# Roots from squares of the 512 tokens' x, keys and attention weights multiplied in two parts one pair of slots later, and a reordered end

## The chip, the cores and the metric

One Trainium2 chip, all 8 cores, one program on each. Every core computes 64 of the 512 output tokens and reads all of the weights for itself; no core waits for another. The time is that of the slowest core, in device microseconds (us).

The engines of a core: TensorE (PE: matmuls; PEld: the load of its stationary operand), VectorE (DVE), ScalarE (ACT), GpSimd (POOL), SyncE (SP, which here only issues DMAs). Each works through its own instructions in order, and they wait for each other on semaphores.

## The reference

One layer of a decoder trunk on x of 512 tokens by 1024, in float32, cut to what matters:

```python
xn = rmsnorm(x, mix_norm_g)                 # x * rsqrt(mean(x*x) + eps) * g
p = xn @ w_in                               # 4 mixers' inputs and 4 x 1024 gates
ya = mlstm(aq, ak, av, ao, ai, af)          # weights over earlier tokens, times v; rmsnorm per head
yb = bb * causal_dwconv(bc * bx)
yc = mamba2_mixer(cz, cxbc, cdt)
yd = stick_breaking_attention(sq, sk, sv)   # weights over earlier tokens, times v
g = sigmoid(gates)
x = x + sum_i(g_i * (y_i @ w_lift_i)) @ w_out
x = x + (silu(conv(a)) * conv(b)) @ w_down  # a, b = rmsnorm(x) @ w_up
out = rmsnorm(x)
```

## The kernel before

A core works on its own 64 tokens and on the 512 tokens that end with them (`x_win`, feature by token, 8 tiles of 128 features; `x_keys`, the same x token by feature, 4 blocks of 128 tokens, in the tile `keys`). All weights come as one stream of 170 units of 128x1024 float32 (512 KB each) in a fixed order (`ORDER`), issued by SP into a ring of slots. A slot's unit may be loaded when what lay in it before is used; `ring_slots()` deals the slots out.

**Parts.** TensorE multiplies float32 as such in several passes (the trace records such a matmul twice). For most products the kernel instead splits each operand in two parts that TensorE takes in one pass (type fp32r): ACT copies the unit to `w_hi` (`hi_until(n)`), DVE subtracts that from the unit to get `w_lo` (`lo_until(n)`), and TensorE adds three products, hi x hi, hi x lo and lo x hi. There are five places for parts, so ACT can be at most five split units ahead of TensorE. Units in `WHOLE` are multiplied unsplit.

**Slots of the program.** The mixer half runs in 15 slots, s = 0 to 14, each written out by hand on every engine. In slot s TensorE does `batch(s)` (four units, 64 to 70 tokens by 512 columns, 24 matmuls) and, while s < 7, `window(s + 1)` (one unit by all 512 tokens, 24 matmuls). Small products stand between them. Some batches are turned round: ACT copies the result out of PSUM (`rows_put`, tile `rows_tok`), and TensorE transposes it (`turned{b}`) at the start of the next slot. Batch 11 is one of these; its transposes stand ahead of `batch(12)`.

**Roots.** The products use x without its norm, and the results are scaled by rsqrt(mean(x*x)) per token. Before, these come from three places: `sq_o` (own tokens), and `sq_k` (squares of the four key blocks on ACT, `r_key`), from which DVE builds `r_diag` and TensorE spreads it (`key_roots`, L608) to `r_win`, by which DVE scales every window (L1393). `window(2)` needs the bank of `window(0)`, so it waits for that scaling.

**Weights times x.** `weighted_x(k, x, weights)` (L664) multiplies the attention weights, 264 columns (4 heads by 66 tokens), with the scaled `keys`, for feature tile k, over the four key blocks, in float32. x is "a" (mLSTM, weights `ea`, slots 11 and 12, four tiles each) or "d" (stick-breaking, weights `d_w`, after slot 14, eight tiles). ACT moves each result to `z` (L1062), and `values` multiplies `z` with four units of the value weights (slot 13 for "a").

**The end.** The last hidden columns (`hidden(UPS - 1)`) are multiplied in float32 with the last two units (L944); then come the sum with the residual, the squares, the root, and `y_out`, which is stored in two halves.

## Time and profile before

| what | value |
|---|---|
| median of 3 runs | 379.04 us (378.81 to 382.16) |
| the profiled execution's own time | 378.78 us |
| its span on the slowest core, core 1 | 377.0 us |
| spans of the 8 cores | 373.9 to 377.0 us |
| busy: TensorE, DVE, ACT, POOL | 358.4, 256.9, 235.1, 2.5 us |
| read from memory | 94.86 MB, 252 GB/s over the span |

The span runs from the core's first to its last instruction; 1.8 us of the execution's time lie outside it. All rows below are of core 1 unless they say otherwise.

### The profile page before, as it was taken

The numbers are of one execution on the slowest core, as the hardware profiler recorded it, in microseconds if no ns is written. First come the engines' busy times: TensorE is split into PE (matmuls) and PEld (weight loads), VectorE is DVE, ScalarE is ACT, GpSimd is POOL, SyncE is SP. The second block draws the span as 40 slices with busy tenths as digits, with TensorE's granted clock in tenths as the row PEclk, the third lists the DMA queues.
The fourth block names the chain that finished last, engine by engine and source line by source line (L and its number), as shares of the span: only waits on it lengthen the run. The fifth ranks groups of instructions, "written<-read, shape, count | busy, mean of one in ns | idle before, by whom it ended". The sixth has DMA issues, their size and how long they took to land. (4 is left out here: it accounts for less than half of the span.)

```text
span 377.0 us, 4805 instructions; the slowest of 8 cores (373.9 to 377.0 us)
## 1 busy us (share of the span) xinstructions
PE 358.4 (95%) x1733; PEld 239.5 (64%) x1733; DVE 256.9 (68%) x417; ACT 235.1 (62%) x358; POOL 2.5 (1%) x8
## 2 busy tenths in 40 slices
PE   8999699999999999999899999999999999999993
PEld 6657377767767878967677776844444555655550
DVE  1765598879969656568575331268457899898883
ACT  3766866976896255483755453132359988877852
POOL 0000000000000000000000000000010000000000
PEclk9999889999999999999999999999999999999998
DMA  7999949678638468807999998899999999999901
GB/s 185 299 315 341 326 136 303 215 219 231 214 96 243 165 223 229 277 0 208 309 336 340 336 295 288 239 322 309 329 306 245 292 328 321 344 328 306 323 6 28
DMA packets 26679, 95.70 MB, mean 254 GB/s; under 512 B 3022, under 2 KB 3294, under 8 KB 26656
## 3 DMA queue, kind: packets, MB, share of 16 engines
q1 hardware_dynamic: 26224, 94.46, 79.4%
q0 software_dynamic: 288, 0.81, 1.0%
q8 instruction: 14, 0.23, 0.3%
q10 hardware_dynamic: 144, 0.14, 0.1%
q14 instruction: 9, 0.07, 0.1%
HBM read 94.86 MB, written 0.26 MB: 252 GB/s over the span
## 5 line engine op out<-in xcount | busy, mean ns | idle before, releaser
L1326 DVE TENSOR_TENSOR w_lo<-raw,w_hi 128x1024 fp32r<-128x1024 f32 x63 | 75.3, 1220 | 26.1 <-ACT w_hi L982 26.1
L982 ACT ACTIVATE w_hi<-raw 128x1024 fp32r<-128x1024 f32 x63 | 64.7, 1051 | 21.7 <-DMA raw<-w_stream 9.3
L599 PE MATMUL ps_O<-w_hi,xo_hi 128*66 128x512 f32 (+1 forms) x120 | 47.7, 398 | 0.3 <-DVE w_lo L1326 0.3
L599 PE MATMUL ps_O<-w_lo,xo_hi 128*66 128x512 f32 (+1 forms) x120 | 47.1, 393 | 0.0
L599 PE MATMUL ps_O<-w_hi,xo_lo 128*66 128x512 f32 (+1 forms) x120 | 47.1, 392 | 0.0
L643 PE MATMUL ps_P<-xn_hi,w_hi 128*128 128x512 f32 x64 | 27.0, 423 | 3.9 <-DVE w_lo L1326 2.0
L1326 DVE TENSOR_TENSOR w_lo<-raw_more,w_hi 128x1024 fp32r<-128x1024 f32 x22 | 26.4, 1220 | 4.8 <-ACT w_hi L982 4.7
L643 PE MATMUL ps_P<-xn_hi,w_lo 128*128 128x512 f32 x64 | 26.1, 408 | 0.0
L643 PE MATMUL ps_P<-xn_lo,w_hi 128*128 128x512 f32 x64 | 26.0, 406 | 0.0
L599 PE MATMUL ps_P<-w_hi,x_hi 128*66 128x512 f32 x56 | 23.8, 424 | 0.8 <-issue 0.7
L599 PEld LDWEIGHTS ps_O<-w_lo,xo_hi 128*66 128x66 f32 (+1 forms) x120 | 16.4, 137 | 11.2
L599 PEld LDWEIGHTS ps_O<-w_hi,xo_hi 128*66 128x66 f32 (+1 forms) x120 | 16.4, 137 | 10.7 <-DVE w_lo L1326 0.8
L982 ACT ACTIVATE w_hi<-raw_more 128x1024 fp32r<-128x1024 f32 x22 | 22.6, 1053 | 0.7 <-PE ps_O L599 0.7
L599 PEld LDWEIGHTS ps_O<-w_hi,xo_lo 128*66 128x66 f32 (+1 forms) x120 | 16.4, 137 | 10.1
L599 PE MATMUL ps_P<-w_lo,x_hi 128*66 128x512 f32 x56 | 22.1, 394 | 0.0
L599 PE MATMUL ps_P<-w_hi,x_lo 128*66 128x512 f32 x56 | 22.0, 393 | 0.0
L1331 DVE SCALAR_TENSOR_TENSOR f_cv<-ps_O,vec,f_cv 128x64 f32<-128x64 f32 x88 | 18.9, 277 | 2.5 <-ACT f_cv L1266 2.1
L1266 ACT ACTIVATE f_cv<-ps_O,vec 128x64 f32<-128x64 f32 x44 | 14.2, 403 | 8.7 <-PE ps_O L872 8.6
L643 PEld LDWEIGHTS ps_P<-xn_hi,w_hi 128*128 128x128 f32 x64 | 12.7, 198 | 8.5 <-DVE vr L1393 2.4
L933 PE MATMUL ps_M<-down_hi,h_parts 128*128 128x512 f32 x36 | 17.6, 488 | 0.0
L956 ACT ACT_TABLE_LOAD x13 | 16.7, 1283 | 1.4 <-PEq L1874 1.2
L664 PE MATMUL ps_P<-ea,keys 128*128 128x264 f32 x64 | 14.8, 387 | 0.9 <-ACT z L1062 0.9
(331 smaller groups left out, 687.8 us busy)
## 6 DMA issues: line engine op xcount, KB each, us to landing
raw<-w_stream SPq DMA_DIRECT2D x80, 512.0 KB, 7.3
raw_more<-w_stream SPq DMA_DIRECT2D x46, 512.0 KB, 12.4
raw_ssm<-w_stream SPq DMA_DIRECT2D x10, 512.0 KB, 12.6
raw_mid<-w_stream SPq DMA_DIRECT2D x8, 512.0 KB, 6.4
raw_late<-w_stream SPq DMA_DIRECT2D x8, 512.0 KB, 9.2
raw_last<-w_stream SPq DMA_DIRECT2D x7, 512.0 KB, 12.2
xw<-x_win SPq DMA_DIRECT2D x4, 512.0 KB, 9.8
raw_early<-w_stream SPq DMA_DIRECT2D x4, 512.0 KB, 18.7
```

The lines of the kernel that those rows point to most:

```text
L599: ins = pe.matmul(ps[0:x.shape[-1], :], x[:, k0 + k, :], w[:, c], start=(first and k == 0 and q == 0), stop=(last and k == 1 and q == 2))
L643: ins = pe.matmul(ps[:, :], w[:, c], x[:, k, :], start=(k == 0 and q == 0), stop=(k == KD - 1 and q == 2))
L664: ins = pe.matmul(ps[:, 0:SC], keys[:, j, k * P:k * P + P], weights[:, :, j * OWN:j * OWN + OWN] if x == "a" else weights[:, j, :], start= ...
L933: ins = pe.matmul(ps[:, :], h_parts[:, f, :], w[:, e * T:e * T + T], start=(f == 0 and q == 0), stop=False, skip_group_check=True)
L956: act.preload_act_table_set(name)
L982: act.activation(parts_of(u)[0], place, ACT.Copy).then_inc(S["hi_made"], 1)
L1266: act.activation(f_cv[:, t % 2, n, :], ps_of(f"up_turn{t}")[:, n * OWN + HALO:(n + 1) * OWN], ACT.Identity, bias=tap_of(t, n, 3), scale=ta ...
L1326: dve.tensor_tensor(parts_of(u)[1], raw_of(u)[0], parts_of(u)[0].bitcast(F32), ALU.subtract)\
L1331: return dve.scalar_tensor_tensor(out=out, in0=x, scalar=w, in1=out, op0=ALU.mult, op1=ALU.add)
```

## The change

- **Roots.** ACT squares `x_win` itself (`x_squares`, four pieces of 128x1024, between the splits of the first units), DVE adds the eight feature tiles (`add_squares`), one float32 matmul ahead of `batch(1)` sums and spreads them (`square_sums`), ACT makes `r_win` from it, and six matmuls of one column between the second and third unit of `batch(1)` (`turn_roots`) turn it into `r_tok` and `r_key`. `sq_o`, `sq_k`, `r_diag` and their products go. ACT stands after the root until DVE has copied the turned ones.
- **Loads.** The four loads of `keys` move from behind the tenth unit to ahead of unit `("win", 6)`, behind a wait for the square sums. `consts` is issued after the unit of window 1, not before it.
- **Keys and attention weights.** The copies that scaled `keys` in slots 3 and 4 go. ACT makes `keys_hi` (two blocks in slot 11, two in 12) and `a_hi` (slot 12), DVE `keys_lo` (slots 12 and 13) and `a_lo` (slot 13). The "a" products move from slots 11 and 12 to 13 and 14, each with three fp32r matmuls for one float32 matmul; `values` of "a" moves to the end of slot 14, and its units in the stream with it. The "d" products are done in parts too (`dw_hi`, `dw_lo`).
- **Room.** `keys_hi` lies on four of the eight slots `raw_more` of the weight ring, which are therefore free only when the last "d" product is done (`d_z`).
- **The end.** Own taps of the last hidden columns ahead of the split of the ones before, the product with the final gain ahead of the root, and the scaling of the two output halves shared by DVE and ACT. The loads of the final gain and of the residual copy move from POOL to the end of SP's list, that of `x_own_tok` ahead.

```diff
@@ ring_slots()
-    last.update({RING + r: (PAST_SCORES, 0) for r in range(EXTRA)})
+    last.update({RING + r: (LATE_FROM if r >= EXTRA - KEY_ROOM else PAST_SCORES, 0) for r in range(EXTRA)})
@@ TensorE
             for q, u in enumerate(batch_units(b)):
+                if b == 1 and q == 2:
+                    turn_roots()
 ...
+            hi, lo = weights
             for j in range(NB):
-                ins = pe.matmul(ps[:, 0:SC], keys[:, j, k * P:k * P + P], weights[:, :, j * OWN:j * OWN + OWN] if x == "a" else weights[:, j, :],
-                                start=(j == 0), stop=(j == NB - 1))
+                for q, (key, w) in enumerate(((keys_hi, hi), (keys_hi, lo), (keys_lo, hi))):
+                    ins = pe.matmul(ps[:, 0:SC], key[:, j, k * P:k * P + P],
 ...
+            if s == 1:
+                square_sums()
             batch(s)
-            if s == 1:
-                key_roots()
 ...
-                pe.wait_ge(S["keys_scaled"], NB)
-            if s in (11, 12):
-                for k in range(4 * (s - 11), 4 * (s - 11) + 4):
-                    weighted_x(k, "a", ea)
-
             if s == 13:
+                pe.wait_ge(S["keys_split"], NB)
+                pe.wait_ge(S["heads_split"], 1)
+            if s in (13, 14):
+                for k in range(4 * (s - 13), 4 * (s - 13) + 4):
+                    weighted_x(k, "a", (a_hi, a_lo))
@@ ScalarE
+            if s in (11, 12):
+                for j in (2 * s - 22, 2 * s - 21):
+                    act.wait_ge(S["keys_loaded"], 16 * NB)
+                    act.activation(keys_hi[:, j, :], keys[:, j, :], ACT.Copy, scale=r_key[:, j:j + 1])\
+                        .then_inc(S["keys_hi_made"], 1)
+            if s == 12:
+                act.wait_ge(S["a_den_in"], NB - 1)
+                act.wait_ge(S["d_suffix"], NB)
+                act.activation(a_hi[:], ea[:], ACT.Copy).then_inc(S["heads_hi_made"], 1)
@@ VectorE
+            if s in (12, 13):
+                for j in (2 * s - 24, 2 * s - 23):
+                    dve.wait_ge(S["keys_hi_made"], j + 1)
+                    dve.scalar_tensor_tensor(out=keys_lo[:, j, :], in0=keys[:, j, :], scalar=r_key[:, j:j + 1],
+                                             in1=keys_hi[:, j, :].bitcast(F32), op0=ALU.mult, op1=ALU.subtract)\
+                        .then_inc(S["keys_split"], 1)
+            if s == 13:
+                dve.wait_ge(S["heads_hi_made"], 1)
+                dve.tensor_tensor(a_lo[:], ea[:], a_hi[:].bitcast(F32), ALU.subtract).then_inc(S["heads_split"], 1)
```

**TensorE from batch 11 to the turn of its rows.** Before, the last matmuls of batch 11, the sum of the denominators (L836), two products of weights with keys, and the transposes of batch 11:

```order
L599 MATMUL ps_O<-w_hi,xo_lo 66x512
L599 MATMUL ps_O<-w_lo,xo_hi 66x512
L836 MATMUL ps_M<-rs_a,cst 128x264
L664 MATMUL ps_P<-ea,keys 128x264 x16
L705 MATMUL ps_O<-cst,rows_tok 128x66 x4
L599 MATMUL ps_O<-w_hi,xo_hi 66x512
```

and now, with L861 the sum and L738 the transposes:

```order
L615 MATMUL ps_O<-w_hi,xo_lo 66x512
L615 MATMUL ps_O<-w_lo,xo_hi 66x512
L861 MATMUL ps_M<-rs_a,cst 128x264
L738 MATMUL ps_O<-cst,rows_tok 128x66 x4
L615 MATMUL ps_O<-w_hi,xo_hi 66x512
```

The products have gone from between the two; the transposes follow batch 11 directly.

**ACT from the exponential of the stick-breaking weights (end of slot 10) into slot 12.** Before:

```order
L1187 ACTIVATE d_w<-d_w 128x1056
L982 ACTIVATE w_hi<-raw 128x1024 x2
L982 ACTIVATE w_hi<-raw_more 128x1024
L1042 ACTIVATE rows_tok<-ps_O,r_tok 66x512
L1062 ACTIVATE z<-ps_P,vec 128x264
L982 ACTIVATE w_hi<-raw_more 128x1024
L1062 ACTIVATE z<-ps_P,vec 128x264 x3
L956 ACT_TABLE_LOAD
L1100 ACTIVATE ao<-ps_O 128x264
L982 ACTIVATE w_hi<-raw_more 128x1024 x3
```

and now:

```order
L1208 ACTIVATE d_w<-d_w 128x1056
L1126 ACTIVATE keys_hi<-keys,r_key 128x1024 x2
L1011 ACTIVATE w_hi<-raw 128x1024 x2
L1011 ACTIVATE w_hi<-raw_more 128x1024
L1061 ACTIVATE rows_tok<-ps_O,r_tok 66x512
L1011 ACTIVATE w_hi<-raw_more 128x1024
L985 ACT_TABLE_LOAD
L1119 ACTIVATE ao<-ps_O 128x264
L1126 ACTIVATE keys_hi<-keys,r_key 128x1024 x2
L1131 ACTIVATE a_hi<-ea 128x1056
L1011 ACTIVATE w_hi<-raw_more 128x1024 x2
```

Two copies of key blocks now stand ahead of the copy of batch 11's rows (`rows_tok`), and two more with `a_hi` ahead of the next splits.

**DVE in slots 12 and 13, now** (`rs_a` are the denominators, L1673 their reciprocal; before, the same rows stand there without `keys_lo` and `a_lo`):

```order
L1356 TENSOR_TENSOR w_lo<-raw_more,w_hi 128x1024
L1497 SCALAR_TENSOR_TENSOR keys_lo<-keys,r_key,keys_hi 128x1024 x2
L1356 TENSOR_TENSOR w_lo<-raw_more,w_hi 128x1024 x2
L1356 TENSOR_TENSOR w_lo<-raw_query,w_hi 128x1024
L1519 TENSOR_TENSOR y_lo<-yb,y_hi 128x132
L1669 SCALAR_TENSOR_TENSOR rs_a<-ps_M,en_bc 128x264
L1671 TENSOR_TENSOR rs_a<-rs_a,ps_M 128x264
L1673 RECIPROCAL rs_a<-rs_a 128x264
L1356 TENSOR_TENSOR w_lo<-raw_query,w_hi 128x1024
L1497 SCALAR_TENSOR_TENSOR keys_lo<-keys,r_key,keys_hi 128x1024 x2
L1502 TENSOR_TENSOR a_lo<-ea,a_hi 128x1056
```

`a_lo`, on which the first "a" product waits, is the last of this row.

## Rows read from the trace of the kernel before

**Rows 1.** Windows of core 1: length, busy time (and instructions) of each engine, clock, DMA share, GB/s.

```profile
40.00:50.00 10.00, 6.49 (x15) 4.58 (x16) 8.41 (x15) 9.26 (x14) 0.00 (x0) 0.69 0.77 263
```

**Rows 2.** Timeline of TensorE: start, length, engine, line, what, [idle before <-releaser].

```profile
28.64 0.50 PE L643 MATMUL ps_P<-xn_hi,w_hi 128*128 128x512 f32 x1 [1.26 <-DVE w_lo L1326]
...
41.95 1.10 PE L608 MATMUL ps_M<-r_diag,cst 128*128 128x512 f32 x2 [2.04 <-DVE r_diag L1379]
44.61 0.80 PE L643 MATMUL ps_P<-xn_hi,w_hi 128*128 128x512 f32 x1 [1.56 <-DVE vr L1393]
45.20 0.63 PE L643 MATMUL ps_P<-xn_hi,w_lo 128*128 128x512 f32 x1
...
53.01 0.39 PE L599 MATMUL ps_O<-w_hi,xo_hi 128*66 128x512 f32 x1
```

**Rows 3.** Timeline of ACT at the end of slot 0.

```profile
41.99 1.28 ACT L956 ACT_TABLE_LOAD   x1
43.28 0.68 ACT L989 ACTIVATE gate<-ps_O,r_tok 66x512 f32<-66x512 f32 x1
```

**Rows 4.** The page's costliest groups: busy us, mean ns | idle before, releaser.

```profile
L1326 DVE TENSOR_TENSOR w_lo<-raw,w_hi 128x1024 fp32r<-128x1024 f32 x63 | 75.3, 1220 | 26.1 <-ACT w_hi L982 26.1
L982 ACT ACTIVATE w_hi<-raw 128x1024 fp32r<-128x1024 f32 x63 | 64.7, 1051 | 21.7 <-DMA raw<-w_stream 9.3
```

**Rows 5.** Timeline of DVE in slot 1: the taps.

```profile
45.44 4.55 DVE L1331 SCALAR_TENSOR_TENSOR xs<-vr,vec,xs 128x511 f32<-128x511 f32 x6 [0.29 <-ACT xs L1048]
```

**Rows 6.** Groups by line, TensorE, columns as in rows 4: weights times keys.

```profile
L664 PE MATMUL ps_P<-ea,keys 128*128 128x264 f32 x64 | 14.8, 387 | 0.9 <-ACT z L1062 0.9
L664 PE MATMUL ps_P<-d_w,keys 128*128 128x264 f32 x64 | 14.7, 388 | 0.9 <-ACT z L1062 0.9
```

**Rows 7.** Timeline of TensorE, two matmuls in parts next to each other.

```profile
157.80 0.28 PE L816 MATMUL ps_M<-qp_lo,xn_hi 128*128 128x264 f32 x1
157.92 0.28 PE L816 MATMUL ps_M<-qp_hi,xn_lo 128*128 128x264 f32 x1
```

**Rows 8.** Timeline of TensorE from slot 11 to the first lift.

```profile
175.90 3.72 PE L664 MATMUL ps_P<-ea,keys 128*128 128x264 f32 x16
180.57 3.83 PE L664 MATMUL ps_P<-ea,keys 128*128 128x264 f32 x16 [0.95 <-ACT z L1062]
184.24 0.41 PE L705 MATMUL ps_O<-cst,rows_tok 66*128 66x66 f32 x4
...
230.96 0.59 PE L599 MATMUL ps_P<-w_hi,y_hi 128*66 128x512 f32 x1
```

**Rows 9.** Timeline of ACT in slots 10 to 12.

```profile
175.66 1.08 ACT L1187 ACTIVATE d_w<-d_w 128x1056 f32<-128x1056 f32 x1 [7.10 <-DVE d_w L1618]
...
179.49 0.67 ACT L1042 ACTIVATE rows_tok<-ps_O,r_tok 66x512 f32<-66x512 f32 x1
```

**Rows 10.** Timeline of ACT in slot 3: two key blocks scaled.

```profile
67.35 2.18 ACT L1109 ACTIVATE keys<-keys,r_key 128x1024 f32<-128x1024 f32 x2
```

**Rows 11.** Timeline of DVE: three pieces of slots 9 to 12.

```profile
163.74 1.26 DVE L1602 SCALAR_TENSOR_TENSOR d_sp<-d_s,d_w 128x1056 f32<-128x1056 f32 x1 [5.66 <-ACT d_w L1183]
...
181.13 0.87 DVE L1334 SCALAR_TENSOR_TENSOR yc<-zs,vec,rs_c 128x66 f32<-128x66 f32 x4
...
192.27 1.80 DVE L1631 RECIPROCAL rs_a<-rs_a 128x264 f32<-128x264 f32 x1
```

**Rows 12.** Windows of core 4, columns as in rows 1.

```profile
96.00:100.00 4.00, 4.00 (x12) 3.13 (x11) 3.97 (x6) 3.94 (x6) 0.00 (x0) 0.57 0.63 163
```

**Rows 13.** Waits of SP's queue: total us, times, longest.

```profile
SPq L549 <- PE ps_P L664: 13.6, 1, 13.6
```

**Rows 14.** The end on ACT.

```profile
363.20 0.31 ACT L1275 ACTIVATE h_parts<-h 128x128 fp32r<-128x128 f32 x1 [2.33 <-DVE h L1718]
363.41 1.27 ACT L1266 ACTIVATE f_cv<-ps_O,vec 128x64 f32<-128x64 f32 x4
```

**Rows 15.** The chain that ended last: start, us, what.

```profile
372.88 0.74 DVE y_out L1766
```

More of the change, by code:

```diff
@@ L98, in slot_units @@
         return [u for q in range(4) for u in (batch_units(s)[q], ("qk", q))]
-    return batch_units(s) + ([("win", s + 1)] if s + 1 < WINDOWS else []) + ([("value", n) for n in range(4)] if s == 13 else [])
+    return batch_units(s) + ([("win", s + 1)] if s + 1 < WINDOWS else []) + ([("value", n) for n in range(4)] if s == 14 else [])
 def up_units(t):
@@ L306, in build @@
     r_tok = m.put("r_tok", [P, 2])
-    r_key = m.put("r_key", [P, 2, NB])
+    r_key = m.put("r_key", [P, NB])
     OWN_ROOM = m.at
@@ L385, in build @@
     g = Map(FEAT)
-    x_own_tok = g.put("x_own_tok", [OWN, D])
+    g.at += 4 * D
     x1 = g.put("x1", [OWN, D])
@@ L549, in _ @@
             sp.dma_start(dst, w_stream[n]).then_inc(sem, 16)
+        sp.wait_ge(*read("out0"))
+        sp.wait_ge(*read("out1"))
+        sp.dma_start(x1_res[OUT:P, :], x1[HALO:OWN, :]).then_inc(S["res_loaded"], 16)
+        sp.dma_start(final_bc[:], final).then_inc(S["final_loaded"], 16)
         for e in range(2):
-            sp.wait_ge(S["y_made"], e + 1)
+            sp.wait_ge(S["y_high" if e else "y_low"], 1)
             sp.dma_start(out_tok[:, e * T:e * T + T], y_out[:, e * T:e * T + T]).then_inc(S["out_stored"], 16)
@@ L601, in rows_of, with square_sums, turn_roots @@
             ins.then_inc(S["split_used"], 1)
-        def key_roots():
+        def square_sums():
             ps = take("n1")
-            pe.wait_ge(S["n1_diag"], 1)
-            pe.matmul(ps[:, :], ones, r_diag[:, :], start=True, stop=True).then_inc(S["n1_sum"], 1)
+            pe.wait_ge(S["cst_loaded"], 16)
+            pe.wait_ge(S["n1_acc"], 4)
+            pe.matmul(ps[:, :], ones, sq_w[:, 0, :], start=True, stop=True).then_inc(S["n1_sum"], 1)
+        def turn_roots():
+            ps = take("r_turn")
+            pe.wait_ge(S["n1_rstd"], 1)
+            for j in range(NB):
+                pe.matmul(ps[:, j:j + 1], r_win[0:1, j * P:j * P + P], one[0:1], start=True, stop=True)
+            pe.matmul(ps[0:REACH, NB:NB + 1], r_win[0:1, T - REACH:T], one[0:1], start=True, stop=True)
+            pe.matmul(ps[0:OWN, NB + 1:NB + 2], r_win[0:1, T - OWN:T], one[0:1], start=True, stop=True)\
+                .then_inc(S["r_turned"], 1)
         def d_query(i):
@@ L850, in _ @@
                 window(s + 1)
-        ps = take("a_sum")
-        pe.wait_ge(S["a_sq"], 1)
-        pe.matmul(ps[:, 0:SC], ones, sq_a[:].rearrange("p h t -> p (h t)"), start=True, stop=True).then_inc(S["a_sum"], 1)
-        pe.wait_ge(S["d_w_made"], 1)
+        pe.wait_ge(S["heads_split"], 2)
         for k in range(KD):
-            weighted_x(k, "d", d_w)
+            if k == 3:
+                ps = take("a_sum")
+                pe.wait_ge(S["a_sq"], 1)
+                pe.matmul(ps[:, 0:SC], ones, sq_a[:].rearrange("p h t -> p (h t)"), start=True, stop=True)\
+                    .then_inc(S["a_sum"], 1)
+            weighted_x(k, "d", (dw_hi, dw_lo))
         lift(0)
@@ L1187, in _ @@
                 act.activation(d_w[:], d_w[:], ACT.Exp).then_inc(S["d_exp"], 1)
-            if s in (11, 12):
-                for k in range(4 * (s - 11), 4 * (s - 11) + 4):
+            if s in (13, 14):
+                for k in range(4 * (s - 13), 4 * (s - 13) + 4):
                     z_put(k)
@@ L1762, in _ @@
         dve.wait_ge(S["n3_rstd"], 1)
[L1763 to L1767 removed]
+        dve.wait_ge(S["x2_gained"], 1)
+        dve.tensor_scalar(y_out[:, 0:T], x2_lo[:, 0:T], st[0:OUT, 7:8], None, op0=ALU.mult).then_inc(S["y_low"], 1)
     ctx.close()
```

174 lines of the change are left out of this document (86 added, 88 removed).

## The prediction

> **What bounds the kernel now.** I read the windows of ten microseconds first. TensorE is busy nearly everywhere, so what counts is where it stands still, and the worst window is 40 to 50 us: 6.49 us busy, at a mean clock of 0.69 [rows 1]. TensorE's timeline shows why: it stops at 39.91 (41.95 less 2.04), does the float32 matmul that spreads the roots, stops again, starts `window(2)` at 44.61 and then works at half pace, a matmul every 0.43 us, until about 50.3; batch 2 begins at 53.01 [rows 2]. Behind slot 10 the order of ACT and DVE matters, so I read their timelines beside TensorE's there. ACT waits for the stream 9.3 us in all of its main group of splits [rows 4]; weights that come late are no large part. The end is a short chain from the last hidden columns to the store [rows 14, 15]. I sum against the profiled execution, 378.78 us, which is 0.26 us under the median of 379.04.
>
> **The early stretch.** What goes: both waits and the spreading matmul. What comes on TensorE: one float32 matmul of 128x512 ahead of batch 1 (its like, two records, took 1.10 from start to end [rows 2]; I take 0.9 in the stream) and six one-column matmuls, for which I take 0.7 (no row of this shape; bounds 0.3 to 1.1, the latter as if it were the big one). The load of `consts` no longer stands ahead of window 1's unit, so the wait of 1.26 at 28.64 goes [rows 2]. The squares (4 on ACT, 1.06 each by the split of the same 1024 columns, and 4.3 us of sums on DVE [rows 4]) lie beside batch 0 and window 1; the added splits then fall due 0.3 later at batch 0's last unit. So batch 1 would end at 39.9 - 1.3 + 0.3 + 0.9 + 0.7 = 40.5; I take 40.3.
>
> But a new wait stands behind it. The roots are turned in the middle of batch 1, done at 37.4; DVE copies them by 37.9; and ACT, which stands until then, must still load a table (1.28), make gate 0 (0.68) [rows 3], and split window 2's unit (1.05 on ACT, 1.22 on DVE [rows 4]): 37.9 + 4.2 = 42.1. The explicit split ahead of the gate is gone from the code. So `window(2)` starts at 42.1, not 44.61. At full clock its 24 matmuls take 24 x 0.232 = 5.6, and batch 2 begins at 47.7 to 47.9 rather than 53.01: **-5.1**. DVE must then do the six taps (4.55 [rows 5]) and four splits by 51.3 (42.1 + 4.55 + 4 x 1.16), and TensorE wants the last at 51.9: it holds by half a microsecond. In slots 3 and 4 ACT loses the scaling of the keys (2.18 for two [rows 10]), so later slots follow. The four key loads go in where the stream has air; no cost.
>
> **The late stretch, in the time of before** (all of it comes 5.1 earlier). A tile of float32 products is 8 records; 16 records take 3.72 [rows 8], so 1.85 a tile. In parts a tile is 12 matmuls 0.12 apart [rows 7], 1.46. Sixteen tiles: -6.2; the float32 rate holds for all, the rate in parts is that of the same shape in the score products. Two waits of 0.9 for `z` [rows 6] go as well, one of 0.55 comes between the "a" tiles and `values`. With no new wait that is about -7.
>
> Two waits come. **First, the turn of batch 11.** It ends at 175.5; before, four tiles of products (175.90 to 184.24 [rows 8]) lay between it and its transposes, now nothing does. ACT starts the exponential at 175.66, having stood 7.10 for DVE [rows 9], then does two key blocks (2.18 [rows 10]), three splits (3.1 [rows 4]) and only then the rows (0.67): 176.65 + 2.18 + 3.05 + 0.6 = 182.4. Even without the key blocks it was 180.1 [rows 9]. TensorE, ready at 176.0, waits 6.4. Batch 12 runs from 182.7 to 188.3.
>
> **Second, the parts for "a".** DVE gets its splits from ACT at 179.8, 180.8 and 181.8 and is through them at 183.4; `yc` (0.87 [rows 11]), `d_w` (0.4) and one split take it to 185.8. Then come two key blocks (1.26 for 1056 columns [rows 11], so 2.5) to 188.3; three splits that ACT hands over only at 189.2, 190.2 and 191.2 (after its table, `ao`, two more key blocks and `a_hi`: 183.4 + 1.3 + 0.3 + 2.2 + 1.0 + 1.0), to 192.7; the denominators with the reciprocal (2.7, of it 1.80 [rows 11]) to 195.6; one split to 196.8; two key blocks to 199.3; `a_lo` to 200.5. TensorE finishes batch 13 at 194.6 at the earliest and waits to 200.5. From there: four tiles 5.9, batch 14 5.6, four tiles 5.9, the wait of 0.55, `values` 7.0, eight tiles 11.7, one sum 0.45: 237.5, against 230.96 for the first lift before [rows 8]. **+6.5**: 7 saved, some 12 waited, 1 lost in batch 13 for splits that come late.
>
> **The weight stream.** Four ring slots are shut until the last "d" product. SP already stood 13.6 us for that product before [rows 13]; now four more units stand behind it. The stream idles some 8 us there and falls behind by about what TensorE does. I put it at 0; bounds 0 to 4 x 1.6 = 6.4 if the weights' lead at the end is used up.
>
> **The end.** The own taps started at 363.41, held by a part that itself waited 2.33 for the hidden columns before [rows 14]. Now they come first and DVE's last taps, after one more split, start about 1.0 sooner. The final gain is multiplied beside the squares; after the root one scaling on each engine (0.4 and 0.6) stands in place of two of 0.74 [rows 15] in a row: 0.6. Together **-1.6** (bounds -0.5 to -2.2). The two loads moved to SP's end land before the last matmuls are over; if not, each 1 us late is 1 us.
>
> **The clock.** On core 1 the two waits ended at 44.61, and 13 matmuls followed 0.43 instead of 0.23 apart: 2.7 us. The mildest fall that a row shows is a mean clock of 0.57 over four microseconds: 4 x 0.43 = 1.7 [rows 12]. The early wait of now (40.3 to 42.1) is shorter than the two together, so 0 to 2.7. After the first late wait a fall costs nothing, since the second wait takes it up. After the second, 0 to 2.7. I take 1.7 at each of the two places, nearest to the shorter waits: **+3.4**. The Trainium skill ("TensorE: Matmul & The Clock Gate", section "Why this matters for your kernels") wants no idle gaps between bursts of matmuls, else TensorE drops to half rate; by it a change that trades 7 us of matmuls for 12 us of standing would come out slower than its idle time alone tells. The half rate at 45.20 agrees; with no fall at all the sum is 3.4 lower, with the dear one twice 2.0 higher.
>
> **Sum.** 378.8 - 5.1 + 6.5 + 0 - 1.6 = 378.6 with no fall of the clock, and + 3.4 = **382.0 us**.
>
> **Rivals.**
> - *The parts are ready in time* (my queues of ACT and DVE are too long, since both have idle time in the trace: DVE 26.1 us behind ACT's splits [rows 4]). Then the late stretch is -7: 378.8 - 5.1 - 7 - 1.6 = 365.1, 366.8 with one fall. Against it: the sums above hold no idle time in DVE between 185.8 and 200.5 worth 2 us, and ACT's start at 175.66 is that of the trace. The Trainium skill ("Perfetto Trace Analysis", section "Identifying Performance Opportunities") says to improve the most-contended engine; by that TensorE's shorter products would come off the time in full. Chance 0.06.
> - *Only one of the two waits bites*, the second being short since the splits come sooner or batch 12 is slow: 382.0 - 6 - 1.7 = 374.3. What speaks for it is that my row of DVE's work is a sum of a dozen pieces, each of which could start sooner; against it, that ACT hands over three of the splits only from 189.2 on. Chance 0.12.
> - *Slower: the clock.* The standing of 6.4 and then 6 us drops TensorE to 1.2 GHz, and the fall after the parts arrive catches the "a" tiles at 0.24 apart. It decides from the point where two falls cost 2.7 each: 378.6 + 5.4 = 384.0, and with the stream's lead gone, up to 4 more, or a slowed batch 13 that outlasts the second wait, 386. For it: all that core 1 shows after a wait over 2 us is the dear fall. Chance 0.28.
> - *The early gain fails:* the new chain through ACT is as long as the old one and the clock falls as before, so -1 instead of -3.4: 384.4. Chance 0.06.
>
> The forecast has the rest, 0.48, from 378.6 (no fall) to 384.
>
> **The numbers.** A run of this kernel tells a difference of about 1% from none, so 375.2 to 382.8 is "same". Below it: the first rival and most of the second, 0.15. Above it: the third and fourth, 0.34, less 0.03 of the third that ends under it, and 0.08 of the forecast's own spread: 0.39. Same: 0.46. The range leaves out the first rival and the worst of the third: 373.5 to 386.5.
>
> **What would show it.** `window(2)` starting at about 42.1, with TensorE idle about 2 us before it, and batch 2 near 48. TensorE idle about 6 us between batch 11 and its transposes, near 171 to 177, released by ACT's `rows_tok`; and again ahead of the first product with `a_hi`, released by `a_lo`. A tile of products at 1.46. The last matmuls about 1 us sooner behind the last taps. The forecast is wrong if the second wait is under 3 us, if TensorE waits for weights after the "d" products, or if the clock stays at 2.4 GHz throughout.

## The result, and the profile after

| | before | changed |
|---|---|---|
| timings | 378.54 to 382.16 us, median 378.81 | 384.51 and 386.30 us |
| ratio, with 95% interval | 1 | **1.0163**, 1.0115 to 1.0211 |
| profiled execution's own time | 378.78 us | 386.30 us |
| its span, slowest core | 377.0 us (core 1) | 384.5 us (core 6) |
| median span of the eight cores | 375.9 us | 380.6 us |
| busy on the slowest core: TensorE, DVE, ACT | 358.4, 256.9, 235.1 us | 359.3, 264.9, 236.2 us |

The change makes the kernel 1.6% slower, by two timings. In its three others, 396.8 to 415.4 us, the cores of one die or of both ran some per cent longer at a lower clock, as happens to most kernels here now and then, and such timings are left out here and below.

The forecast was 382.0 us, 0.8% slower. The table follows the work through the program, by the starts on TensorE in the two traces: core 1 in both, and the median of the eight cores.

| start of | before, core 1 | changed, core 1 | before, median | changed, median |
|---|---|---|---|---|
| `window(2)` | 44.6 | 42.4 | 44.1 | 42.2 |
| batch 2 | 53.0 | 48.0 | 52.2 | 47.8 |
| batch 11 | 169.9 | 165.6 | 169.4 | 165.1 |
| batch 12 | 184.5 | 178.5 | 184.0 | 178.0 |
| batch 13 | 196.9 | 185.4 | 196.5 | 185.8 |
| batch 14 | 209.7 | 204.5 | 209.3 | 203.7 |
| first lift | 231.0 | 236.8 | 229.9 | 236.1 |
| end of the last instruction | 377.0 | 381.3 | 375.9 | 380.6 |

Up to batch 14 the changed kernel is ahead. Between batch 13 and the first lift it loses 17 us on core 1, of which some 14 are the "a" products, which in the kernel before stood between batches 11 and 13 and so explain no loss. What the late part costs in all is the change of the lead from batch 11 to the first lift: 4.3 ahead to 5.8 behind, 10.1 us.

The spans first. Core 1, on which the prediction worked, is 3.2 us shorter than core 6, on which the time is read:

```profile
core 1: 381.3 us, clock 0.975
...
core 6: 384.5 us, clock 0.971
```

**The early stretch**, core 1. The windows of the changed kernel (columns as in [rows 1]):

```profile
40.00:50.00 10.00, 8.23 (x36) 5.80 (x35) 8.79 (x10) 7.88 (x10) 0.00 (x0) 1.00 0.20 68
170.00:180.00 10.00, 3.69 (x16) 2.25 (x15) 6.13 (x12) 8.58 (x9) 0.00 (x0) 0.72 1.01 295
...
190.00:200.00 10.00, 5.32 (x24) 4.68 (x23) 9.25 (x9) 3.22 (x6) 0.00 (x0) 0.75 1.01 342
```

The window that was the worst, 40 to 50 us, has gone from 6.49 us busy at a clock of 0.69 [rows 1] to 8.23 at 1.00. The two worst are now 170 to 180 and 190 to 200. TensorE's timeline in the first of these places answers to [rows 2]:

```profile
42.44 0.47 PE L673 MATMUL ps_P<-xn_hi,w_hi 128*128 128x512 f32 x1 [1.77 <-DVE w_lo L1356]
42.75 0.40 PE L673 MATMUL ps_P<-xn_hi,w_lo 128*128 128x512 f32 x1
42.98 0.40 PE L673 MATMUL ps_P<-xn_lo,w_hi 128*128 128x512 f32 x1
...
48.05 0.41 PE L615 MATMUL ps_O<-w_hi,xo_hi 128*66 128x512 f32 x1
```

One wait of 1.77 us stands where two stood, and the matmuls behind it are 0.23 apart, not 0.43. The wait ends with DVE's `w_lo`, and what holds that up is on ACT, as [rows 3] let one expect: it stands for the copy of the turned roots, loads the table, makes the gate, and only then splits window 2's unit:

```profile
38.11 1.28 ACT L985 ACT_TABLE_LOAD   x1 [2.88 <-DVE r_key L1454]
39.41 0.68 ACT L1018 ACTIVATE gate<-ps_O,r_tok 66x512 f32<-66x512 f32 x1
39.99 1.04 ACT L1011 ACTIVATE w_hi<-raw 128x1024 fp32r<-128x1024 f32 x1
```

**The late stretch**, core 1, TensorE. These rows answer to [rows 8]; "issue" in the second wait means that the profile shows no semaphore for it:

```profile
178.12 0.68 PE L738 MATMUL ps_O<-cst,rows_tok 66*128 66x66 f32 x4 [6.32 <-ACT rows_tok L1061]
...
195.74 0.56 PE L696 MATMUL ps_P<-a_hi,keys_hi 128*128 128x264 f32 x1 [4.68 <-issue]
...
216.95 1.97 PE L707 MATMUL ps_M<-z,raw 128*128 128x66 f32 x16 [0.77 <-ACT z L1081]
...
236.84 0.43 PE L615 MATMUL ps_P<-w_hi,y_hi 128*66 128x512 f32 x1
```

Both late waits of the forecast are there. ACT ahead of the first, where [rows 9] had the exponential, three splits and the rows in a row:

```profile
171.40 1.08 ACT L1208 ACTIVATE d_w<-d_w 128x1056 f32<-128x1056 f32 x1 [7.10 <-DVE d_w L1660]
172.39 2.17 ACT L1126 ACTIVATE keys_hi<-keys,r_key 128x1024 fp32r<-128x1024 f32 x2
174.47 1.99 ACT L1011 ACTIVATE w_hi<-raw 128x1024 fp32r<-128x1024 f32 x2
176.36 1.04 ACT L1011 ACTIVATE w_hi<-raw_more 128x1024 fp32r<-128x1024 f32 x1
177.31 0.67 ACT L1061 ACTIVATE rows_tok<-ps_O,r_tok 66x512 f32<-66x512 f32 x1
```

DVE ahead of the second. `a_lo` ends at 195.64, TensorE starts at 195.74, which names the releaser that the row on TensorE leaves open:

```profile
189.20 1.80 DVE L1673 RECIPROCAL rs_a<-rs_a 128x264 f32<-128x264 f32 x1
190.92 1.16 DVE L1356 TENSOR_TENSOR w_lo<-raw_query,w_hi 128x1024 fp32r<-128x1024 f32 x1
192.00 2.47 DVE L1497 SCALAR_TENSOR_TENSOR keys_lo<-keys,r_key,keys_hi 128x1024 fp32r<-128x1024 f32 x2
194.39 1.25 DVE L1502 TENSOR_TENSOR a_lo<-ea,a_hi 128x1056 fp32r<-128x1056 f32 x1
```

**The end of core 6**, ACT, shows where its 3.2 us over core 1 went. It waits for the last units, and TensorE waits for it:

```profile
364.61 1.06 ACT L1011 ACTIVATE w_hi<-raw_more 128x1024 fp32r<-128x1024 f32 x1 [0.70 <-DMA raw_more<-w_stream]
366.35 1.06 ACT L1011 ACTIVATE w_hi<-raw_last 128x1024 fp32r<-128x1024 f32 x1 [0.68 <-DMA raw_last<-w_stream]
367.31 0.67 ACT L1284 ACTIVATE up_tok<-ps_P,st 66x512 f32<-66x512 f32 x1
```

TensorE of core 6 there:

```profile
368.03 0.46 PE L901 MATMUL ps_O<-cst,up_tok 66*128 66x66 f32 x4 [1.76 <-ACT up_tok L1284]
...
369.01 0.63 PE L962 MATMUL ps_M<-down_hi,h_parts 128*128 128x512 f32 x1
```

1.76 us of standing, and then eight matmuls 0.43 apart for 0.23, another 1.6. From the first lift to the end core 6 takes 147.9 us, core 7, which has one late weight (ACT waits 0.61 us), 145.1, and the six others 144.4 to 144.5.

### The profile page after: what moved, and what is told of

Its sections match the earlier page's. It is cut to its first block, busy times and chain, and to the rows that moved or that the text cites. A ratio compares the mean times of both kernels' runs of the same rounds, so it can differ in the third digit from the quotient of the medians.

```text
span 384.5 us, 4953 instructions; the slowest of 8 cores (379.0 to 384.5 us)
## 1 busy us (share of the span) xinstructions
PE 359.3 (93%) x1805; PEld 243.2 (63%) x1805; DVE 264.9 (69%) x423; ACT 236.2 (61%) x352; POOL 1.5 (0%) x6
## 4 chain that ended last, share of the span: by engine, by line
PE 74%; DMA 8%; DVE 8%; ACT 7%; issue 2%; SPq 0%; ACTq 0%; DVEq 0%
PE ps_O L615 15%; PE ps_P L615 12%; PE ps_P L673 11%; PE ps_P L604 11%; PE ps_P L696 6%; DMA raw_last<-w_stream 5%; PE ps_M L962 4%; DVE w_lo L1356 3%; DMA xw<-x_win 3%; PE ps_M L707 2%; PE ps_O L707 2%; ACT w_hi L1011 2%; PE ps_P L645 2%; PE ps_P L841 2%; PE ps_M L841 2%
## 5 line engine op out<-in xcount | busy, mean ns | idle before, releaser
L1356 DVE TENSOR_TENSOR w_lo<-raw,w_hi 128x1024 fp32r<-128x1024 f32 x64 | 76.2, 1220 | 27.4 <-ACT w_hi L1011 27.4
L615 PE MATMUL ps_O<-w_hi,xo_hi 128*66 128x512 f32 (+1 forms) x120 | 49.3, 411 | 0.3 <-DVE w_lo L1356 0.3
L615 PE MATMUL ps_O<-w_hi,xo_lo 128*66 128x512 f32 (+1 forms) x120 | 48.1, 401 | 0.0
L615 PE MATMUL ps_O<-w_lo,xo_hi 128*66 128x512 f32 (+1 forms) x120 | 48.1, 401 | 0.0
L1356 DVE TENSOR_TENSOR w_lo<-raw_more,w_hi 128x1024 fp32r<-128x1024 f32 x21 | 25.3, 1218 | 8.6 <-ACT w_hi L1011 8.6
L673 PE MATMUL ps_P<-xn_hi,w_hi 128*128 128x512 f32 x64 | 25.7, 402 | 3.1 <-DVE w_lo L1356 2.4
L1011 ACT ACTIVATE w_hi<-raw_more 128x1024 fp32r<-128x1024 f32 x21 | 21.7, 1050 | 5.9 <-PE ps_P L615 3.8
L673 PE MATMUL ps_P<-xn_lo,w_hi 128*128 128x512 f32 x64 | 25.0, 391 | 0.0
L673 PE MATMUL ps_P<-xn_hi,w_lo 128*128 128x512 f32 x64 | 25.0, 391 | 0.0
L1081 ACT ACTIVATE z<-ps_P,vec 128x264 f32<-128x264 f32 x16 | 7.6, 480 | 25.1 <-PE ps_P L696 25.0
```

The source lines that it names most:

```text
L615: ins = pe.matmul(ps[0:x.shape[-1], :], x[:, k0 + k, :], w[:, c], start=(first and k == 0 and q == 0), stop=(last and k == 1 and q == 2))
L673: ins = pe.matmul(ps[:, :], w[:, c], x[:, k, :], start=(k == 0 and q == 0), stop=(k == KD - 1 and q == 2))
L1011: act.activation(parts_of(u)[0], place, ACT.Copy).then_inc(S["hi_made"], 1)
L1356: dve.tensor_tensor(parts_of(u)[1], raw_of(u)[0], parts_of(u)[0].bitcast(F32), ALU.subtract)\
```

## The experiments

Eleven kernels, one of them run twice. In the tables "lift" is the start of the first lift and "end" the end of the last instruction, both the median of the eight cores of the profiled execution; the ratio is that of the timings to those of the kernel before in the same session.

### The parts of the change apart

The new roots alone: the hunks of the change on roots and key loads; the late products and the end stay those of before, and the scaling of the keys moves:

```diff
-            if s in (3, 4):
-                for q in (2 * s - 6, 2 * s - 5):
-                    act.activation(keys[:, q, :], keys[:, q, :], ACT.Copy, scale=r_key[:, 1, q:q + 1])\
+            if s in (8, 9):
+                for q in (2 * s - 16, 2 * s - 15):
+                    act.wait_ge(S["keys_loaded"], 16 * NB)
+                    act.activation(keys[:, q, :], keys[:, q, :], ACT.Copy, scale=r_key[:, q:q + 1])\
```

> The kernel before with the new roots and the moved loads alone; the products of keys and attention weights stay in float32 in slots 11, 12 and behind 14 as before, and the end stays as it was. The scaling of the keys, which needs the later key loads, stands in slots 8 and 9 in place of 3 and 4. My account of the changed kernel (early stretch worth 5.0 us on core 1, from batch 2 at 53.0 to batch 2 at 48.0) expects all that follows to come 4.5 to 5 us sooner: about 374.0 us against 378.8. The rival, that the weight stream holds the end (its last units land only 7 to 9 us before their use in the kernel before), expects the gain to be used up by the last units: 377 to 379.

With the reordered end beside it (own taps first, gain ahead of the root, output halves shared), run twice:

> The same with the reordered end beside it (own taps first, final gain ahead of the root, the output halves shared by the two engines); the two late loads stay on GpSimd's queue. In the changed kernel the stretch from the first product of the second half to the last matmul took 1.0 us less than before and the root and output some 0.2 less. So this should be 1.2 us under the run with the early part alone, about 372.8. If the end only looks shorter because everything ahead of it is late, it is level with that run.

> The kernel with the new roots and the reordered end alone a second time, since the first time gave one undisturbed timing only, and that with one core 5.6 us longer than the seven others for a fall of the clock between 123 and 132 us. The seven other cores ended at 369.3 to 370.8, so about 372.5 where no core has such a fall: 0.985 of the kernel before. If such a fall on one of eight cores is the rule, the time is again 376 to 378.

The four ring slots shut, and nothing else:

```diff
-    last.update({RING + r: (PAST_SCORES, 0) for r in range(EXTRA)})
+    last.update({RING + r: (LATE_FROM if r >= EXTRA - KEY_ROOM else PAST_SCORES, 0) for r in range(EXTRA)})
...
+            elif RING + EXTRA - KEY_ROOM <= RING_SLOT[n] < RING + EXTRA:
+                sp.wait_ge(S["d_z"], KD)
```

> The kernel before with one thing changed: four of the eight slots of the weight ring that open after the scores open only after the last d product. Nothing is put in them. My prediction put this at 0 with bounds 0 to 6.4 us, since TensorE never waited for a weight. In the changed kernel the weights were some 10 us later at the middle of the program and core 6 waited for them at its end. If the shut slots alone cost the lead, this kernel comes to 380 to 385 us, with its slowest cores waiting for the last units; if the lead is only used up where TensorE also lags, it stays within 0.5 us of 378.8.

| kernel | batch 2 | batch 11 | lift | end | timings, us | ratio |
|---|---|---|---|---|---|---|
| before | 52.2 | 169.4 | 229.9 | 375.9 | medians 378.1 to 380.0 | 1 |
| roots alone | 47.8 | 165.8 | 225.9 | 372.0 | 374.2, 374.6, 376.4 | 0.992 (0.989 to 0.995) |
| roots and end | 47.7 | 165.5 | 225.4 | 370.0 | 377.5 | none |
| the same again | 47.9 | 165.6 | 225.5 | 370.1 | 373.1 to 375.5 | **0.990 (0.988 to 0.992)** |
| slots shut alone | 50.6 | 167.9 | 229.9 | 375.8 | 379.6 to 381.4 | 1.007 (1.004 to 1.009) |
| the whole change | 47.8 | 165.1 | 236.1 | 380.6 | 384.5, 386.3 | 1.016 (1.012 to 1.021) |

The roots alone give 3.9 us on the median core (4.2 by cores 0 to 5 alone; cores 6 and 7 of that execution end at 389). From the first lift to the end a core takes 146.0 us without the reordered end and 144.6 with it, so the end gives 1.4. The rest of the change, with its late products, takes 380.6 - 370.0 = **10.6 us** back. The weights did not hold back what the roots gave, against the rival.

The shut slots alone cost 0.7%. On their own they slow the place in the "d" products, and how is worth seeing, since TensorE never waits for a weight itself. ACT, core 6 of that kernel:

```profile
216.51 1.06 ACT L979 ACTIVATE w_hi<-raw 128x1024 fp32r<-128x1024 f32 x1 [3.45 <-DMA raw<-w_stream]
217.47 0.67 ACT L986 ACTIVATE gate<-ps_O,r_tok 66x512 f32<-66x512 f32 x1
219.56 1.06 ACT L979 ACTIVATE w_hi<-raw 128x1024 fp32r<-128x1024 f32 x1 [1.42 <-DMA raw<-w_stream]
220.52 0.83 ACT L1059 ACTIVATE z<-ps_P,vec 128x264 f32<-128x264 f32 x2
```

TensorE of the same core:

```profile
221.03 12.64 PE L661 MATMUL ps_P<-d_w,keys 128*128 128x264 f32 x48 [2.52 <-ACT z L1059]
```

ACT stands for the weights of a later lift with `z` queued behind the split, and TensorE stands for `z`, 2.52 us where core 1 of before stood 0.90 [rows 6]. Behind it the clock falls too (0.53 from 222 to 224 us): the six tiles take 12.3 us for 10.6. It is not the matter of one core. Six of the eight stand 1.7 to 2.6 us there, where in the kernel before two stand 0.90 and 0.98, and from batch 11 to the lift the median core takes 61.9 us for 60.2. The table's medians are level all the same because this execution was 1.6 us ahead at batch 2, before any of the four slots matters. In the five timings the slowest core was at 377.7 to 379.6 and most others at 374 to 377.

### What the late waits are made of

Filling both waits with matmuls of no use:

```diff
+            if s == 11:
+                fill(26)
             if s == 13:
+                fill(25)
                 pe.wait_ge(S["keys_split"], NB)
```

> The changed kernel, with matmuls of no use in TensorE's two late waits: 26 behind the sum of the denominators and 25 ahead of the first product of keys with the weights for a, so that TensorE hardly stands still; the waits themselves stay. It tells what the clock costs. My prediction: the fall after the first wait costs nothing, since the second wait takes it up; the fall after the second costs what its 24 matmuls at 0.22 apart in place of 0.126 show, 2.3 us. So the time goes from 384.5 to 386 down to about 382.5 (0.6 per cent less than the changed kernel). If the clock is the larger part of the loss, batch 12 at full speed would bring everything 5 us sooner: 380.

Its rows on TensorE, core 0:

```profile
171.99 6.16 PE L696 MATMUL ps_M<-xo_hi 128*70 128x490 f32 x26
178.66 0.44 PE L736 MATMUL ps_O<-cst,rows_tok 66*128 66x66 f32 x4 [0.52 <-ACT rows_tok L1062]
...
190.69 5.74 PE L696 MATMUL ps_M<-xo_hi 128*70 128x490 f32 x25
196.28 0.36 PE L688 MATMUL ps_P<-a_hi,keys_hi 128*128 128x264 f32 x1
196.48 0.29 PE L688 MATMUL ps_P<-a_lo,keys_hi 128*128 128x264 f32 x1
```

The clock stays at 1.00 from 170 to 200 on every core. Batch 12 takes 5.6 us where it took 6.8 to 8.2 in the changed kernel, and yet the first "a" product starts 30.1 us behind the start of batch 11, as it did without the filling (195.74 less 165.6): `a_lo`, which ends at 196.17 here, comes no sooner. On the median core the lift is at 234.4 for 236.1, the end at 378.8 for 380.6, though this execution reached batch 11 0.6 us later. Counted from batch 11 the lift comes after 68.6 us on seven cores (core 1 had a fall of its own, below) and after 70.0 to 71.2, median 70.9, in the changed kernel: **2.4 us** is what the clock costs behind the second wait, and behind the first it costs nothing. The time itself missed its expectation: the one timing, 387.2, is that of core 1.

The rows of batch 11 first in ACT's slot 11:

```diff
+            if s == 11:
+                rows_put(11)
             if s in (11, 12):
                 for j in (2 * s - 22, 2 * s - 21):
```

> The changed kernel with one thing moved: ScalarE copies batch 11's rows first, ahead of the two key blocks and three splits. TensorE then has its transposes about 5 us sooner and the first wait falls from 6.3 to about 1.5 us, but the splits of batch 12 still come from the same queue. My account, that the second wait ends with a_lo at the end of VectorE's queue, expects a_lo at the same time (195.6) and the second wait longer by what the first lost, so no gain at the first lift (236.1 on the median core) and a time within 1 us of the changed kernel. If the first wait is a loss of its own, the lift comes 4 to 5 us sooner.

TensorE, core 1:

```profile
172.13 0.44 PE L730 MATMUL ps_O<-cst,rows_tok 66*128 66x66 f32 x4 [1.40 <-ACT rows_tok L1053]
176.33 0.45 PE L607 MATMUL ps_O<-w_hi,xo_hi 128*66 128x512 f32 x1 [2.38 <-DVE w_lo L1350]
...
184.88 0.44 PE L607 MATMUL ps_O<-w_hi,xo_hi 128*66 128x512 f32 x1 [2.36 <-DVE w_lo L1350]
...
194.68 0.56 PE L688 MATMUL ps_P<-a_hi,keys_hi 128*128 128x264 f32 x1 [3.85 <-issue]
```

The wait of 6.3 is 1.40, and three others have taken its place. Batch 12 starts 5.1 us sooner on the median core (172.9 for 178.0), batch 13 3.5 sooner, batch 14 0.2, the lift 0.2 (235.9). Ratio 1.014 (1.011 to 1.017). So the first wait was no loss of its own: `a_lo` ends 30.0 us behind the start of batch 11 in all three kernels. What sets the pace from 171 to 196 is the work queued on ACT and DVE.

The same parts made sooner, in the 7.1 us that ACT stands for the exponential's input:

```diff
@@ ScalarE, slot 11 and end of slot 10
+            if s == 11:
+                rows_put(11)
...
+                for j in range(NB):
+                    act.activation(keys_hi[:, j, :], keys[:, j, :], ACT.Copy, scale=r_key[:, j:j + 1])\
+                        .then_inc(S["keys_hi_made"], 1)
...
+                act.activation(a_hi[:], ea[:], ACT.Copy).then_inc(S["heads_hi_made"], 1)
+                hi_until(made[0] + 1)
                 act.wait_ge(S["d_arg"], 1)
@@ VectorE
-            if s in (12, 13):
+            if s == 11:
+                lo_until(made[0] + 1)
+            if s in (11, 12):
...
-            if s == 13:
+            if s == 12:
+                lo_until(lead(batch_units(s)[1]))
                 dve.wait_ge(S["heads_hi_made"], 1)
```

> The changed kernel with the same parts made sooner: ScalarE makes all four blocks of keys_hi, a_hi and the first split of batch 12 in the 7.1 us in which it stood ahead of the exponential, and then the rows of batch 11; VectorE makes two blocks of keys_lo in slot 11 (where it stood 3.8 us), two in slot 12, and a_lo ahead of the last two splits of slot 12 and of the denominators. My account (the two waits are the queues of ScalarE and VectorE) expects the first wait at about 1.5 us and a_lo at 190 to 191 in place of 195.6: the first lift 5 us sooner on the median core (231), some 377.5 to 379 us. If the queues are not the cause, nothing moves.

ACT, core 1, with its gap filled:

```profile
164.00 4.26 ACT L1202 ACTIVATE keys_hi<-keys,r_key 128x1024 fp32r<-128x1024 f32 x4
168.16 1.07 ACT L1206 ACTIVATE a_hi<-ea 128x1056 fp32r<-128x1056 f32 x1
169.14 1.05 ACT L1011 ACTIVATE w_hi<-raw 128x1024 fp32r<-128x1024 f32 x1
171.18 1.08 ACT L1209 ACTIVATE d_w<-d_w 128x1056 f32<-128x1056 f32 x1 [0.99 <-DVE d_w L1664]
172.18 0.67 ACT L1061 ACTIVATE rows_tok<-ps_O,r_tok 66x512 f32<-66x512 f32 x1
```

The lift is at 230.5 on the median core, 5.6 us sooner than in the changed kernel, the end at 374.9, the ratio 1.006 (1.003 to 1.009), from seven timings of 377.7 to 382.6. It leaves out five more, 385.1 to 387.1, in which one to four single cores lie 5 to 13 us above the quickest, and so flatters this kernel. `a_lo` was ready at 185.4, sooner than expected, and no longer bound: the wait among the "a" products is now for `z`, 1.92 us at 195.55 on core 1. `z` in turn stands behind the split of a unit that has not landed:

```profile
194.07 1.06 ACT L1011 ACTIVATE w_hi<-raw_more 128x1024 fp32r<-128x1024 f32 x1 [2.93 <-DMA raw_more<-w_stream]
```

ACT stands 2.7 to 4.2 us there on all eight cores. The queues were the cause, and with 5.6 of the 10.6 us gone the next bound shows: weights that come late.

On top of this, all "a" products behind batch 14, and the same with the splits of later units behind `z`:

```diff
@@ TensorE (z_put on ScalarE likewise)
-            if s in (13, 14):
-                for k in range(4 * (s - 13), 4 * (s - 13) + 4):
+            if s == 14:
+                for k in range(KD):
                     weighted_x(k, "a", (a_hi, a_lo))
@@ ScalarE, the second kernel alone
-            hi_until(lead(batch_units(b)[2]))
+            hi_until(SPLIT_BY[("gate", 7, 3)] if b == 14 else lead(batch_units(b)[2]))
...
                     z_put(k)
-                    hi_until(min(made[0] + 1, lead(batch_units(b)[3])))
+                    if k >= 4:
+                        hi_until(min(made[0] + 1, lead(batch_units(b)[3])))
```

> As the one before, with all eight a products behind batch 14 rather than four behind batch 13 and four behind 14, so that VectorE has one batch more (5.6 us) before a_lo is needed. The sum of VectorE's work from 171.7 (twelve splits 14.6, keys_lo 4.9, a_lo 1.3, denominators 2.7, the rest 1.6: 25 us) ends near 197; TensorE's three batches from 173 would end at 190 if no split were late. So VectorE is then the bound and gives little: first lift at 229 to 231 on the median core, 0 to 2 us under the kernel before this one. If only a_lo was late, the lift comes at 226.

> As the kernel with all a products behind batch 14, with one thing changed on ScalarE: the splits of the lift units stand behind the fourth z, not between the first ones. There ScalarE waited 7.2 us for a weight with z queued behind it, and TensorE 6.2 us for z. If that queue is the cause of its slow lift (238.3 on the median core), the wait goes and the lift comes at 230 to 232. If the weights themselves are too late for the lift, TensorE waits there instead and the lift stays at 236 or later.

ACT of the first of the two, core 1:

```profile
204.14 1.06 ACT L1011 ACTIVATE w_hi<-raw 128x1024 fp32r<-128x1024 f32 x1 [7.24 <-DMA raw<-w_stream]
205.10 0.84 ACT L1081 ACTIVATE z<-ps_P,vec 128x264 f32<-128x264 f32 x2
```

and its TensorE:

```profile
205.62 0.59 PE L696 MATMUL ps_P<-a_hi,keys_hi 128*128 128x264 f32 x1 [6.23 <-ACT z L1081]
```

The first missed both of its expectations: lift at 238.3, ratio 1.021 (1.018 to 1.024). The cause was neither DVE nor TensorE: with the waits gone, TensorE had outrun the weights, and the split of a unit that had not landed stood ahead of `z`. With the splits behind `z` that wait is gone, and from batch 11 to the lift core 0 takes 63.6 us (164.4 to 228.0) and four others 63.6 to 63.9, for 70.0 to 71.2 in the changed kernel; core 0 ends at 372.4. That is still more than the 59.9 of the kernel with the new roots and the end, where "a" stays in float32: on core 0 TensorE stands five times in that stretch, 1.40, 0.52, 1.87, 1.54 and 0.77 us, where the other kernel stands once, 0.95 us, and sixteen tiles in parts save some 4 us.

The ratio, from four timings, is 1.017 (1.012 to 1.022), for in each of them three to five cores were 3 to 13 us above the quickest, another set every time. There is no trace of these four, but the profiled execution (383.7 us, not in the ratio) is like them: cores 4, 5 and 7 end at 381.3 to 381.8 and the clock of each fell, on core 5 to 0.50 from 125 to 130 us, on cores 4 and 7 during the `values` products. Core 7 (columns as in [rows 1]):

```profile
215.00:220.00 5.00, 5.00 (x26) 5.00 (x25) 0.00 (x0) 0.00 (x0) 0.00 (x0) 0.50 1.00 294
220.00:225.00 5.00, 5.00 (x24) 5.00 (x25) 0.43 (x1) 0.00 (x0) 0.00 (x0) 0.50 0.68 226
```

### Whether parts pay at all

Only the "d" products in parts, on top of roots and end, in three orders on ACT and DVE. The first, with what was the new step:

```diff
+            if s in (13, 14):
+                for j in (2 * s - 26, 2 * s - 25):
+                    act.activation(keys_hi[:, j, :], keys[:, j, :], ACT.Copy).then_inc(S["keys_hi_2"], 1)
+            if s == 14:
+                act.activation(dw_hi[:], d_w[:], ACT.Copy).then_inc(S["dw_hi_2"], 1)
```

> The new roots and the reordered end as in the run with both, with the a products in float32 in slots 11 and 12 as before, and only the d products in parts (key parts made in slots 13 and 14, where ScalarE and VectorE are idle half of the time; four ring slots shut for them). From the traces a float32 product takes 1.73 to 1.76 from start to start and one in parts 1.51, so eight give 1.8 us. Against it, the shut slots cost 1.6 to 4 us ahead of the d products in the run that had them alone. Expected: level with or 1 us under the run with roots and end (median core 370.0); if the saving of 0.39 per product that I predicted were right, 3.1 us under, less what the slots cost.

> As the kernel with the d products alone in parts, with its last two key_hi blocks and dw_hi ahead of ScalarE's wait for ya (it stood there 5.7 us) and with keys_lo and dw_lo ahead of VectorE's ya. The wait of 6.0 us ahead of the d products should go, and the first lift come at about 224 on the median core: 1.8 us of products saved against the run with roots and end (225.4), less 0.3. If the shut ring slots bind there, as they did in the kernel that had them alone (2 us ahead of a d product), it comes at 226 or later and the parts bring nothing.

> As the kernel with the d products alone in parts and the parts made sooner, with the splits of three later lift units behind the first z in place of ahead of them. ScalarE waited 1.9 and 2.6 us there for weights (core 7), with z queued behind, and TensorE 2.6 us for z. If the queue is the cause, the wait of 1.8 to 2.6 us goes and the lift comes at 223.5 to 224 on the median core (225.5 in the run with roots and end alone), the time some 1.5 us under that run: 372.2. If the four shut slots make the weights late for the lift itself, nothing is won.

| kernel | lift | end | timings, us | ratio |
|---|---|---|---|---|
| roots and end, "d" in float32 | 225.5 | 370.1 | 373.1 to 375.5 | 0.990 (0.988 to 0.992) |
| "d" in parts | 232.2 | 376.7 | 379.4 to 381.6 | 1.005 (1.003 to 1.008) |
| parts made sooner | 226.1 | 370.6 | 374.0 to 376.7 | 0.992 (0.990 to 0.995) |
| and `z` ahead of later splits | 225.7 | 370.1 | 373.0 to 378.3 | 0.986 (0.983 to 0.990) |

My first order put two key blocks behind ACT's wait of 5.7 us for `ya`, and TensorE waited 6.0 us for `dw_lo` (core 1): the changed kernel's mistake over again. In the second the first "d" products start on time, and `z` is late by 1.8 to 2.6 us behind two splits that wait for weights. In the third the lift gains 0.4 and not the 2 us expected: on core 1 TensorE waits 1.24 and 0.87 us for `z`, which the first time stands behind a table load, the root of "a" and the split put there, and the second time behind a copy of `ya` for which ACT waits 2.18 us. The ratios of the last and of roots and end overlap, the median cores are level at 370.1. So the quicker products bring nothing that these runs can tell, and both kernels beat the one before.

## Why the prediction was right, and where it was not

The sign, the places and the mechanism of both late waits came out, and the two timings lie inside the range, near its upper end. The sum held on the core that it was made for, and the slowest core was another. Its 382.0 us less the 1.8 outside the span is 380.2; core 1 took 381.3. That it is so near is luck in part: with the clock, the early stretch was to give 3.4 us and gave 5.0, the late one was to cost 8.2 and cost 10.1, and a fall of the clock between them cost 0.7. By its steps:

- **Early stretch, -5.1.** Measured -5.0: `window(2)` at 42.44 (42.1 foreseen), batch 2 at 48.05 (47.7 to 47.9). The wait was 1.77, of about 2. DVE was through its splits at 51.3, as foreseen, and TensorE did not wait for them.
- **The turn of batch 11, 6.4.** Measured 6.32, by the queue named. The order that takes it away shows that it was worth nothing by itself: its 5 us come back in the second wait. The chain of due times had this right, as it lets `a_lo` alone set the end of the second wait; the account of it ("some 12 waited") and the second rival treat the two as a sum.
- **`a_lo` at 200.5, less 5.1.** Measured 195.64 for 195.4. This chain of a dozen pieces on DVE was the term that carried the sum. Counted from the start of batch 11, which core 1 reached 0.8 us later than forecast, it took 30.0 us for 30.6.
- **The clock, +1.7 twice.** The step was wrong in its sizes. After the early wait there was no fall at all: 5.6 us from `window(2)` to batch 2 on all eight cores. After the second late wait four "a" tiles took 8.7 us for 6.0: 2.7 on core 1, at the upper bound, and the filled waits put it at 2.4 on the median core. The two errors (1.7 too much, 1.0 too little) partly cancel. Core 1 also had a fall at 92.5 to 96 us that it had not had before; it was 0.7 us less ahead after it.
- **A float32 tile, 1.85 us.** Wrong: I halved the length of a row of 16 records, which runs on past the start of the matmul behind it. From start to start it is 1.73. The row of before that tells it:

```profile
190.02 7.29 PE L664 MATMUL ps_P<-ea,keys 128*128 128x264 f32 x32
196.94 0.59 PE L599 MATMUL ps_O<-w_hi,xo_hi 128*66 128x512 f32 x1
```

  The row ends at 197.31, 0.37 behind the start of the next. Four tiles in 6.92 us, and six "d" tiles from 220.37 to 230.96, 1.77 each [rows 8]. In parts, the eight "d" tiles of the changed kernel ran from 224.09 to 236.84, less 0.44 for the sum and 0.28 of waiting: 1.50 each. So sixteen tiles save some 4 us, not 6.2. The forecast's lift was chained in absolute times and does not contain the error, but the rival in which the parts are ready in time does: it gave 365.1, and should have given 367.
- **The weight stream, 0 (bounds 0 to 6.4).** This is the term of the sum that was mis-sized. In the changed kernel ACT waits for no weight between 164 and 343 us on any core; then it does so on core 6, and that costs 3.4 us from the first lift to the end, 0.6 on core 7, nothing on the six others. The time is that of the slowest core: 382.0 + 1.1 on core 1 + 3.2 from core 1 to core 6 is the profiled 386.3. The prediction named a wait for weights behind the "d" products as a sign that it is wrong; on core 6 there was one, by way of ACT. In the other timing one core was 1.9 us above the next. The run with the slots shut alone puts the term at 0.7% of the whole. That the lead was used up I had as the upper end only; that the last two units of the kernel before land only some 8 us ahead of their use on core 1 was a reason to weigh it more, as a transfer that is late on one core of eight is late for the kernel.
- **The end, -1.6.** Measured -1.4 by the runs with and without it.
- **Rivals.** The slower one named the clock at 2.7 in two places, and on top of it a stream whose lead is gone. The time came out at 384.5 and 386.3, where it put it, by half of its road: one fall of 2.4 to 2.7, not two, and late weights, on one core. The forecast was 2.5 to 4.3 us low, and this rival, at 0.28, was nearer. The rival in which only one wait bites was right in that the waits are not a sum, and wrong in what follows: 374.3 would have needed `a_lo` sooner.

The Trainium skill ("TensorE: Matmul & The Clock Gate", section "Why this matters for your kernels") asks for no long idle gaps between bursts of matmuls. The trace agrees behind both late waits (the transposes at 178.12 and the "a" products at 195.74 run at half pace) and behind the short early one, where none fell. But 2.04 and 1.56 us of standing with one matmul between them were followed by half pace too [rows 2], and the falls of the last section have no gap over 1.1 us ahead. By the filled waits the clock is 2.4 of the 11.0 us that the stretch from batch 11 to the lift takes more than with "a" in float32 (70.9 for 59.9): the standing itself is the larger loss.

## What to carry to other kernels

A product made cheaper on the bound engine is paid for by the engines that prepare it. Count the preparation (here five pieces on ACT, 5.4 us, and five on DVE, 6.2 us, between 172 and 196) into the queue in which it stands, and ask whose work waits behind each piece; where the preparing engine stands idle ahead of a wait, that is where it belongs. Two waits in a row that hang on the same chain of queued work are one wait: the last due time sets the end, and taking away the first moved the lift by 0.2 us here. Take the time of a pipelined matmul from start to start, never from the length of a row. And room taken from a prefetch ring need not show as a wait of the bound engine for a weight: here it showed as a split that stood in ACT's queue for its unit, with the `z` behind it that TensorE wanted, and at the end on the slowest core alone.
